# Attention rounds of a two-layer encoder: where the gate matmuls, the first scores, the roots and the table loads stand

### What is the reference?

```python
for l in range(DEPTH):                       # 2
    h = rms_norm(x, norm1_g[l]);  z = h @ w_in[l]
    oa = mixer_a(z[..., IN_A:IN_B], ...)     # 8 heads of 64, two key heads, rotary
    ob = mixer_b(z[..., IN_B:IN_C], ...)     # 8 heads of 96, low-rank q and kv
    oc = mixer_c(z[..., IN_C:IN_X], ...)     # window of 128, distance penalty, sink
    ox = memory_cross_attention(z[..., IN_X:IN_G], mem, ...)     # 4 heads
    gates = sigmoid(z[..., IN_G:]).reshape(B, S, N_BRANCH, D)
    merged = sum(gates[:, :, b] * (o_b @ wb_b) for b in branches)
    x = x + merged @ w_out[l]
    x = x + expert_choice_moe(rms_norm(x, norm2_g[l]), ...)
```

### What was edited?

- `gate_slots` takes the round's name. The first chunk of a round gets `FIRST` further slots at unit 0 (one in A, B, X, two in C), the last chunk one slot behind the last turn, ahead of the last outputs. The number of gate matmuls stays; each slot gets smaller.
- `scores(0)` waits for the fourth low piece, `scores(1)` for the fifth, the later ones for the sixth. DVE does four pieces, then the fifth, the first maximum, the sixth, the second maximum.
- `v_high` moves behind the first two `exps`, its low part on DVE behind the third maximum.
- `bc_squares` moves to A0, units 8 to 18, every second one; `bc_roots` to between A0 and A1; the roots for X to ahead of C0. The exponential's table is loaded right behind each set of roots (in A also ahead of A0).
- DVE's sums for C and X run one unit after ACT's squares, and `norm_mem` is cut in four pieces at units 13, 15, 17 and 19 of A0.

```diff
+def gate_slots(name, chunk, chunks):
+    per, front = PER[name], FRONT[name] if chunk == 0 else 0
+    first, behind = FIRST[name] if chunk == 0 else 0, int(chunk == chunks - 1)
+    plan, done = gate_plan(per + front + first + behind)
+    def unit(i):
+        return i - front if i < front else max(0, i - front - first)
+    units = {}
+    for i, parts in enumerate(plan):
+        units.setdefault(unit(i), []).extend(parts)
+    done = {i: max(-1, unit(n)) for i, n in done.items()}
...
+    return units, done
...
+FIRST = {"A": 1, "B": 1, "C": 2, "X": 1}
...
                 exps(0)
                 exps(1)
+                v_high(l, br, it)
...
-                    if br.name == "A" and it == 1 and 2 <= u < 2 + NT:
-                        bc_squares(u - 2)
-                    if br.name == "A" and it == 1 and u == 2 + NT:
-                        bc_roots()
+                    if br.name == "A" and it == 0 and 8 <= u < 8 + 2 * NT and u % 2 == 0:
+                        bc_squares((u - 8) // 2)
...
-                    if br.name == "C" and it == 0 and u == 4:
-                        cx_roots(l, 3).then_inc(x_root.sem, 1)
...
                 for it in range(BR["A"].its):
+                    if it == 1:
+                        bc_roots()
+                    act.preload_act_table(ACT.Exp)
                     turned_ac(l, BR["A"], it)
...
                                 roots(l, [(stat[:, 0:24], BQK)], it + PREP_BP)
+                                act.preload_act_table(ACT.Exp)
...
+                cx_roots(l, 3).then_inc(x_root.sem, 1)
+                act.preload_act_table(ACT.Exp)
                 for it in range(BR["C"].its):
...
-                if u in CX_AT and (it, CX_AT[u]) in CX_PIECES:
-                    h = CX_AT[u]
+                if u - 1 in CX_AT and (it, CX_AT[u - 1]) in CX_PIECES:
+                    h = CX_AT[u - 1]
...
+                for i in range(4 if br.name in "AC" else 0):
+                    low_ac(l, br, it, i)
                 for u in range(ahead):
+                    if br.name in "AC":
+                        low_ac(l, br, it, 4 + u)
                     if br.name == "C":
...
+                    if u == 0:
+                        dve.wait_ge(v_hi.sem, v_hi.at(l, v_index(br, it)))
+                        dve.tensor_tensor(vp[:][..., HD:2 * HD], v_raw(br, it), vp[:][..., 0:HD], ALU.subtract)\
+                           .then_inc(v_lo.sem, 1)
...
-                    if br.name == "A" and it == 0 and u == 4:
-                        norm_mem(l)
+                    if br.name == "A" and it == 0 and u in (13, 15, 17, 19):
+                        norm_mem(l, (u - 13) // 2)
...
-                        pe.wait_ge(prep_lo.sem, prep_lo.at(l, m0 + 5))
+                        pe.wait_ge(prep_lo.sem, prep_lo.at(l, m0 + min(5, 3 + u)))
...
+                for i, m in gate_slots(br.name, nu // per - 1, nu // per)[0][per]:
+                    gate_part(l, g0 + nu // per - 1, i, m, j0 + nu // per - 1)
                 for v in due:
                     output(v)
```

More of the change, by code:

```diff
@@ L150, in gate_plan @@
     return plan, done
[L153 to L158, removed]
+def gate_slots(name, chunk, chunks):
[8 more added lines that the diff above has]
+    done = {i: max(-1, unit(n)) for i, n in done.items()}
+    for u, parts in units.items():
+        assert all(i < 2 or m or u > done[i - 2] + (done[i - 2] >= 0) for i, m in parts)
+    return units, done
 PER = {"A": 12, "B": 12, "C": 8, "X": 12}
 FRONT = {"A": 5, "B": 0, "C": 5, "X": 0}
+FIRST = {"A": 1, "B": 1, "C": 2, "X": 1}
 HI_AT = {12: (1, 3, 5, 7), 8: (0, 2, 3, 5)}
@@ L1104, in attend @@
             def attend(l, br, it, halves):
-                v_high(l, br, it)
                 nu = len(br.units)
@@ L1110, in attend @@
                 for c in range(nu // per):
-                    _, done = gate_slots(per, FRONT[br.name], c)
+                    _, done = gate_slots(br.name, c, nu // per)
                     for i in range(4):
-                        copies.setdefault(c * per + done[i] + 1, []).append((g0 + c, i))
+                        copies.setdefault(c * per + done[i] + (done[i] >= 0), []).append((g0 + c, i))
                 def exps(u):
@@ L1131, in attend @@
                 exps(1)
+                v_high(l, br, it)
+                for g, i in copies.get(-1, []):
+                    gate_copy(l, g, i)
                 for u, (h, s, t, last) in enumerate(br.units):
@@ L1160, in attend @@
                         hi_quarter(l, HI_AT[per].index(u % per), *halves[u // per])
-                for g, i in copies.get(nu, []):
-                    gate_copy(l, g, i)
+                for u in (nu, nu + 1):
+                    for g, i in copies.get(u, []):
+                        gate_copy(l, g, i)
                 for u in (nu - 2, nu - 1):
@@ L1530, in norms_a, with norm_mem @@
                 dve.drain()
[L1532 to L1536, removed]
+            def norm_mem(l, n):
+                t = slice(n % 2 * 2, n % 2 * 2 + 2)
+                if n < 2:
+                    by_stat(mkv[:, t, 0:256], n * 8, 2, 4, HD, stat_m)
+                else:
+                    dve.drain()
+                    by_gain(mkv[:, t, 0:256], g_head[:, 5, :], 2, 4, HD)
             def cx_norm(l, it, u):
-                if u in CX_AT and (it, CX_AT[u]) in CX_PIECES:
-                    h = CX_AT[u]
+                if u - 1 in CX_AT and (it, CX_AT[u - 1]) in CX_PIECES:
+                    h = CX_AT[u - 1]
                     n = CX_PIECES.index((it, h))
@@ L1595, in bc_norm, with low_ac @@
                     dve.drain().then_inc(bc_done.sem, 1)
-            def lows_ac(l, br, it):
+            def low_ac(l, br, it, i):
                 k0 = it * br.nprep + br.prep0
[L1600 to L1611, removed]
-                       .then_inc(prep_lo.sem, 1)
+                c, n = ((0, 512), (512, 256))[i % 2]
+                b = prep_banks[i % 3]
+                dve.wait_ge(prep_ev.sem, prep_ev.at(l, k0 + i))
+                if i < 2:
+                    dve.tensor_tensor(K2[:, 1, c:c + n], b[:, 0:n], K2[:, 0, c:c + n], ALU.subtract)\
+                       .then_inc(prep_lo.sem, 1)
+                    return
+                j = i // 2 - 1
+                dve.tensor_tensor(Q4[HD:P, 2 * j, c:c + n], b[0:HD, 0:n], Q4[0:HD, 2 * j, c:c + n], ALU.subtract)
+                dve.tensor_tensor(Q4[0:HD, 2 * j + 1, c:c + n], b[HD:P, 0:n], Q4[HD:P, 2 * j + 1, c:c + n], ALU.subtract)\
+                   .then_inc(prep_lo.sem, 1)
             def o_low(l, b, k):
@@ L2050, in attend @@
                 per, g0 = PER[br.name], gate_of(br.name, it)
-                front = FRONT[br.name]
-                if not front:
+                if not FRONT[br.name]:
                     pe.wait_ge(prep_ev.sem, prep_ev.at(l, it * br.nprep + (br.prep0 + br.nprep - 1)))
@@ L2103, in attend @@
                         scores(u + 2)
-                    for i, m in gate_slots(per, front, u // per)[0][u % per + (front if u < per else 0)]:
+                    for i, m in gate_slots(br.name, u // per, nu // per)[0][u % per]:
                         gate_part(l, g0 + u // per, i, m, j0 + u // per)
@@ L2127, in heads_ac @@
                         if i:
-                            for part, m in gate_slots(per, front, 0)[0][i - 1]:
+                            for part, m in gate_slots(br.name, 0, len(br.units) // per)[0][i - 1 - front]:
                                 gate_part(l, gate_of(br.name, it), part, m, j)
```

4 lines of the change are left out of this document (removed).

### What does the profiler show before the change?

How to read it: one execution, slowest core, us unless ns; L and a number is a source line. 1 busy time by engine, 2 the same in 40 slices (tenths; PEclk the granted TensorE clock), 3 DMA queues, 4 the chain that set the end, 5 groups by cost and what they waited for, 6 DMA issues and landing times.

```text
span 3303.0 us, 47435 instructions
## 1 busy us (share of the span) xinstructions
PE 3068.3 (93%) x17028; PEld 2471.2 (75%) x17028; DVE 2140.1 (65%) x3000; ACT 1955.4 (59%) x3094; POOL 449.0 (14%) x524
## 2 busy tenths in 40 slices
PE   7999999899989799999999999998999969999997
PEld 7977877677877577777699787777778756777775
DVE  4565544664464788888846654556654548888886
ACT  4366455555443677777744655555554337777775
POOL 0021001111150111111000211111112301111110
PEclk9999999999999899999999999999999989999999
DMA  6112111123632999999941121112226249999996
GB/s 228 54 58 71 47 47 41 53 77 104 231 119 91 345 389 380 388 388 381 353 141 51 55 70 47 51 42 73 71 100 253 99 167 348 383 390 380 389 388 245
DMA packets 265538, 626.51 MB, mean 190 GB/s; under 512 B 15008, under 2 KB 86688, under 8 KB 265280
## 3 DMA queue, kind: packets, MB, share of 16 engines
q1 hardware_dynamic: 257904, 595.18, 48.6%
q0 software_dynamic: 7472, 29.17, 3.5%
HBM read 564.54 MB, written 66.06 MB: 191 GB/s over the span
## 4 chain that ended last, share of the span: by engine, by line
PE 79%; DVE 9%; ACT 5%; issue 2%; POOL 1%; DMA 1%; DVEq 1%; ACTq 0%; POOLq 0%; SPq 0%
PE bank L1983 17%; PE bank L1985 17%; PE bank L1984 17%; PE bank L2043 12%; PE bank L2075 3%; PE bank L2067 2%; PE bank L2094 2%; PE bank L2095 2%; PE bank L2182 1%; PE bank L2298 1%; PE bank L2184 1%; POOL PR L886 1%; ACT PH L1143 1%; DVE PL L1683 1%; PE bank L2064 1%
## 5 line engine op out<-in xcount | busy, mean ns | idle before, releaser
L1431 DVE TENSOR_TENSOR mlo<-mraw,wlo 128x2048 fp32r<-128x2048 f32 x160 | 366.2, 2289 | 112.6 <-ACT wlo L976 109.6
L1984 PE MATMUL bank<-mlo,xsT_hi 128*96 128x512 f32 x1024 | 402.7, 393 | 0.0
L886 POOL TENSOR_SCALAR PR<-PR,prec 128x256 f32<-128x256 f32 (+2 forms) x336 | 191.2, 570 | 1444.7 <-DVE prec L1707 1444.7
L2043 PE MATMUL bank<-hT_lo,whi 128*128 128x512 f32 (+1 forms) x1024 | 383.0, 374 | 0.0
L2043 PE MATMUL bank<-hT_hi,whi 128*128 128x512 f32 (+1 forms) x1024 | 359.1, 351 | 11.7 <-ACT fgs L970 11.7
L976 ACT ACTIVATE wlo<-mraw 128x2048 fp32r<-128x2048 f32 x160 | 305.6, 1911 | 87.2 <-DMA mraw<-in_w_gate_up_dram 62.7
L2043 PE MATMUL bank<-hT_hi,wlo 128*128 128x512 f32 (+1 forms) x1024 | 351.5, 343 | 0.0
L1431 DVE TENSOR_TENSOR mlo<-mraw,whi 128x2048 fp32r<-128x2048 f32 x128 | 290.2, 2288 | 26.9 <-ACT whi L976 26.7
L1143 ACT ACTIVATE PH<-bank 128x256 fp32r<-128x256 f32 (+2 forms) x336 | 159.0, 473 | 219.0 <-PE bank L2095 125.6
L1666 DVE TENSOR_REDUCE nmax<-bank 128x1 f32<-128x512 f32 (+1 forms) x240 | 134.6, 562 | 236.6 <-PE bank L2067 178.3
L1983 PE MATMUL bank<-whi,hT_hi 128*128 128x256 f32 (+1 forms) x960 | 272.8, 284 | 0.0
(11 more groups left out here) (313 smaller groups left out, 7737.6 us busy)
## 6 DMA issues: line engine op xcount, KB each, us to landing
mraw<-in_w_gate_up_dram SPq DMA_DIRECT2D x128, 2048.0 KB, 12.2
mraw_d<-in_w_down_dram SPq DMA_DIRECT2D x96, 1024.0 KB, 16.2
wraw<-in_w_in_dram SPq DMA_DIRECT2D x50, 1024.0 KB, 5.9
mraw<-in_w_down_dram SPq DMA_DIRECT2D x32, 1024.0 KB, 16.8
G<-g_cols SPq DMA_DIRECT2D x16, 1536.0 KB, 10.1
g_cols<-fgs SPq DMA_DIRECT2D x64, 256.0 KB, 2.0
mw_raw<-in_w_branch_dram SPq DMA_DIRECT2D x14, 1024.0 KB, 5.1
o_raw<-o_rows SPq DMA_DIRECT2D x6, 1536.0 KB, 8.6
```

The lines of the kernel that those rows point to most:

```text
L886: pool.tensor_scalar(PR[:, u % 3, 0:n], PR[:, u % 3, 0:n], prec[:, u % 4:u % 4 + 1], 1.0, ALU.mult, ALU.mult).then_inc(p_norm.sem, 1)
L1431: dve.tensor_tensor(m_lo(pos), m_raw(pos), m_hi(pos), ALU.subtract)\
L1984: pe.matmul(out, lhs_hi, rhs_lo, start=False, stop=False)
L2043: ins = pe.matmul(gate_banks[i % 2][:, 0:n], lhs, rhs, start=m == 0, stop=m == 3 * KD - 1)
```

### What were the times without the change?

| what | us |
|---|---|
| median of three runs | 3306.27 (3300.39 to 3307.9) |
| the profiled execution | 3304.8, its span 3303.0 |
| attention rounds, first layer | 158 to 850 of the span |
| attention rounds, second layer | 1793 to 2482 of the span |

### What did the forecast say?

PE, four fifths of the chain that ended last, was taken as the bound, so savings lay in its idle time: 31.8 us a layer, 63.6 for both, plus 14.4 for the clock, 78.0 together, giving 3228, range 3208 to 3262.

### Faster or slower?

Run time went down by 2.1%.

| | median us | runs |
|---|---|---|
| before, same chip | 3303.33 | 3299.86 to 3307.9 |
| changed kernel | 3233.98 | 3232.89 to 3235.18 |

The ratio is 0.9787, 95% interval 0.9774 to 0.9799: faster by 2.1%. The forecast was 3228, the range 3208 to 3262. The profiled execution's span fell from 3303.0 to 3233.3 us, by 69.7.

A forecast was written before the change was run, and what follows sets the result against it.

The forecast's parts named there:

- round ends: PE's wait for the low part behind each round's last turn, filled by a gate slot: 9.9 us a layer saved.
- B between units: B's units: sums one unit later no longer delay the reciprocal, first turns are covered; 12.5 us a layer saved.
- X: Round X: the second slot covers its first turn; 0.7 us a layer saved.
- A0: First round of A: norm_mem in pieces nets 1.2 after 1.0 for squares, its start 1.0; 2.2 us a layer saved.
- A1: Second round of A: 4.8 us of unit waits leave, its start loses 1.6; 3.2 us a layer saved.
- C: Rounds of C: roots leave C0's units, C1's start gains, last chunk's gate-copy waits go; 3.3 us a layer saved.
- half clock, both layers: Stretches in the rounds with PE at half of 2.4 GHz: nine of twelve go, 1.6 us each, 14.4 saved.
- First turns: Start of rounds: the further slot at unit 0 covers the first turn's wait; in B, a slot of 1.2 us.
- Units as the bound: Rival: smaller unit slots make turns wait for POOL, so filled ends bring nothing; 25 us less saved, 3253, chance 0.20.
- Roots costing more: Rival: roots between rounds stall A1 and C0 by 3.6 us each in place of 1.6; 3243, chance 0.10.
- The idle of ACT behind a load: Rival: ACT drains 1.38 us behind each table load, adding 11.0 us; 3239, chance 0.02.
- the queue of DVE at unit 1: Slower case: low parts at round starts delay unit 1's reciprocal, five us at every start; 3318, chance 0.05.

The follow-up runs named there:

- Experiment 1: The changed kernel without the slot behind the last turn, its gate matmuls back in the units: 3257.0 us.
- Experiment 3: The changed kernel with DVE's sums for C and X back in the unit of ACT's squares: 3262.75 us.
- Experiment 4: The changed kernel with the roots for B back at unit 8 of A1, those for X at unit 4 of C0, tables loaded there: 3238.33 us.
- experiment 2: The changed kernel with no further slots at unit 0 (FIRST all 0): 3226.25 us.
- experiment 12: The kernel of experiment 11 with C's gate copies ahead of each unit's exps on ACT: 3203.08 us, ratio 0.9688 to the kernel before.
- experiments 8 and 9: Both on experiment 2, in A and C: six low parts ahead of the maxima, 3225.59 us; unit 0's gate matmuls (C: half) before the third score, 3225.47.
- experiment 10: Experiment 2 with B's squares moved to the z phase and their roots ahead of A0: 3217.59 us.
- 11: The kernel of experiment 10 with the exp table loaded behind the copies of turned Q and K, at A0 and C0: 3213.19 us.

### Why was the prediction right, and where it was off?

The mechanism was right, the saving too large: 78.0 where the medians give 69.4 and the spans 69.7. That 3228 came within 6 of the result is in part luck, for the kernel before, beside it, gave 3303.33, 2.9 less than the median that the saving was taken from. By terms, first layer, us saved, from the lists of waits before and after:

| term | predicted | measured |
|---|---|---|
| round ends | 9.9 | 11.3 - 1.8 = 9.5 |
| B between units | 12.5 | 14.0 - 2.3 = 11.7 |
| X | 0.7 | 0.7 - 0.2 = 0.5 |
| A0 | 2.2 | 0.3 |
| A1 | 3.2 | 7.4 - 4.1 = 3.3 |
| C | 3.3 | 16.6 - 14.0 = 2.6 |
| half clock, both layers | 14.4 | nine stretches as put; PE's busy time fell by 15.1 |

Together 27.9 a layer where 31.8 stood; twice that is 55.8, against 54.2 by PE's idle time in the stretches, for the lists leave out the shortest waits. The prediction's own sign, idle time near 28 us a layer, was missed by 4.8: 32.8. Most of that shortfall stands in A0, B, C and the round ends.

- **A0** is the term that was furthest off. Its start came as predicted (1.36 us idle left of 2.2; 1.2 was put). The squares were put at 1.0, between nothing and the 4.8 of the earlier trace rows; A0's units wait 2.8 with them (1.9 for POOL, 0.7 for the gate copy, 0.14 for a low part), 0.5 more than before. The choice leaned on "every second unit" and did not look at which unit follows a head's last: there `out_half` stands behind the square, and a reciprocal behind that.
- **Round ends.** The slot behind the last turn fills its wait as worked out; 0.34 remains in each round of B, where 0.23 was put. Experiment 1 gives its worth, 23 us with the clock.
- **B.** The view of B's waits, 306 to 573, to hold against the earlier trace rows, leaves 1.1:

```profile
PE bank L2095 <- POOL PR L897: 1.1, 3, 0.6
```

  The rest of the 2.3 is one wait of 1.17 at the end of B3, where the prediction expected what remains (1.5). Experiment 3 confirms the step with 12.2 us a layer.
- **First turns.** Right that the slot covers them, and incomplete: `v_high`'s new place and the early table do so too, and the prediction costed both at nothing. Two covers for one wait cost 7.7 us more than one.
- **A1 and C0.** Roots and loads stall the fourth turns by 1.96 and 1.51. A1's net came out within 0.1, but by two misses that cancel: its start lost 1.1 us (3.2 of waits against 2.2) and not 1.6, and its units still wait 0.8 where nothing was put. Experiment 4 shows how little the roots' new place is worth as a whole.
- **C.** The waits for the gate copy were expected to fall by 1.9 and fell by 1.5 (5.6 to 4.1); the starts and the first chunks together saved 1.1 where 1.4 was put. In C1 the slots moved a wait more than they filled it: its start waits 1.5 us less, and the turns of its first chunk 1.5 more (2.5, where the earlier trace rows has 1.0). That ACT's copy could simply stand ahead of the exps was not seen; it is worth more than any term of C.
- **The clock.** Twelve stretches became three, at A1, C0 and the second layer's C0: one behind the new wait for K, two behind the third score's wait. The prediction let three stand out of six starts that it named; that the number held is luck.
- **The rivals.** Units as the bound: refuted for the round ends by experiment 1. In C's first chunk it held: seven turns in a row wait there, the sign that the prediction gave for it, and with larger slots in experiment 2 these turns and the first one wait 1.9 us a round. Roots costing more: the stall was as worked out, not larger. The idle of ACT behind a load and the queue of DVE at unit 1: no such waits in the rows.

### What carries over to other kernels?

A wait that ends with a semaphore is often made by one instruction that stands a place too early in another engine's queue; ask first what is queued behind each waiting instruction, and whether it can stand one unit later (experiment 3) or one place earlier (experiment 12). Before adding a second cover for a wait, take the first away and look: cover is paid out of other slots, and here the second cost 7 to 8 us and brought nothing. Filling a wait only moves it when the engine that it waits for is itself the pace there (experiments 8 and 9).

### What did the runs show of the hardware?

The half clock does not follow from a wait's length alone. Every round of C in experiments 2, 10 and 11 has a wait of about 1.96 us at its third score; behind it experiments 10 and 11 show a stretch at half clock in all four rounds, experiment 2 in none. Nor does less idle time mean fewer of them: experiment 2 has one in its rounds with 29.9 us idle a layer, experiment 10 has four with 24.6. Behind the many waits of 1 to 2 us of the kernel before there were twelve. So the three that the prediction let stand were a guess that held; what makes a wait of the same length count once and not another time stays open here.

What a stretch at half clock costs depends on who sets the pace in it. From C0's third score to the same turn behind it, experiment 2, without such a stretch, and experiment 10, with one:

```profile
589.31 0.36 PE L2084 MATMUL bank<-K,Q 128*128 128x256 f32 x1 [1.97 <-DVE Q L1628]
601.28 0.44 PE L2095 MATMUL bank<-ident,PR 128*128 128x128 f32 x2 [0.65 <-POOL PR L897]
...
584.78 0.36 PE L2083 MATMUL bank<-K,Q 128*128 128x256 f32 x1 [1.96 <-DVE Q L1627]
597.20 0.44 PE L2094 MATMUL bank<-ident,PR 128*128 128x128 f32 x2 [0.63 <-POOL PR L897]
```

That is 11.97 and 12.42 us: 0.45, not 1.6. In experiment 2 two turns in between wait for POOL, 0.50 and 0.31; in experiment 10 PE at half clock comes later and waits 0.21 for the first and not for the second. In the changed kernel, whose gate slots are there to fill that time, the stretch behind C0's third score costs 1.49: 7.20 us to the next turn that waits (592.33 to 599.53), against 5.71 in C1 without one. So idle time and the clock are not quite separate terms, and a price near 1.6 goes with a stretch that PE bounds.
